# A two-layer decoder trunk on eight cores: the second layer's weights loaded in eight parts each, and a new table of stages

## What was changed

The loads of `sw_w`, `wo1` and `wq` are each cut into eight, one for each 128 rows of the weight (`C = 8`). `sw_w[:, c]` is 640 KB, the others are 512 KB. Each part also waits until ACT has made the diagonal of a given step: `sw_w` steps 76 to 83, `wo1` 84 to 87 and 88 to 91, `wq` 92 to 99. The earlier conditions stay, so a part is issued at the later of the two. The waits for the weights become waits for all eight parts. `BETWEEN` is replaced by another table with the same stages in other places.

```diff
+            def pieces(first, parts, dst, src, loaded):
+                for n, c in enumerate(parts):
+                    sp.wait_ge(diag_ready, first + n + 1)
+                    sp.dma_start(dst[:, c], src[:, c]).then_inc(loaded, 16)
...
             sp.wait_ge(av0_done, UNITS * BLOCKS0)
-            sp.dma_start(sw_w[:], a["sw_w"]).then_inc(sw_w_loaded, 16)
+            pieces(76, range(C), sw_w, a["sw_w"], sw_w_loaded)
             sp.wait_ge(sc_done, QUARTERS * A_BLOCKS)
             sp.dma_start(keys[:], a["keys_mid"]).then_inc(keys_loaded, 16)
             sp.wait_ge(op0_done, QUARTERS * BLOCKS0)
-            sp.dma_start(wo1[:], a["sw_w_o"]).then_inc(wo1_loaded, 16)
+            pieces(84, range(0, 4), wo1, a["sw_w_o"], wo1_loaded)
             sp.wait_ge(x0_ready, BLOCKS0)
             vectors("ln2_0", slice(0, P), ln2_0_loaded)
...
-            sp.wait_ge(rq0_tok_done, QUARTERS * BLOCKS0)
-            sp.dma_start(wq[:], a["pk_wq"][1]).then_inc(wq1_loaded, 16)
...
+            pieces(88, range(4, C), wo1, a["sw_w_o"], wo1_loaded)
             normed("halo", 0)
             vectors("ln1_1", HALVES[0], ln1_1_loaded[0])
+            sp.wait_ge(rq0_tok_done, QUARTERS * BLOCKS0)
+            pieces(92, range(C), wq, a["pk_wq"][1], wq1_loaded)
...
-                pe.wait_ge(sw_w_loaded, 16)
+                pe.wait_ge(sw_w_loaded, 16 * C)
...
     "pe": {
...
-        72: [("turn_exps0", 11)], 75: [("values", 11)], 77: [("turn_first", 4), ("first_queries", 4, 0)],
-        79: [("first_queries", 4, 1)], 82: [("turn_out", 10)], 83: [("turn_out", 11), ("mix", 5)],
...
+        73: [("values", 10)], 77: [("route", 3)], 78: [("turn_exps0", 11), ("turn_first", 4)], 80: [("values", 11)],
+        83: [("turn_out", 10)], 85: [("first_queries", 4, 0), ("first_queries", 4, 1), ("turn_out", 11)],
+        87: [("mix", 5)], 89: [("turn_first", 5)], 90: [("first_queries", 5, 0), ("turn", 0), ("keys_values", 0)],
```

More of the change, by code:

```diff
@@ L63 @@
     "pe": {
[L64 to L74, removed]
@@ new lines @@
+        91: [("first_queries", 5, 1), ("queries", 0, 0), ("queries", 0, 1), ("turn_keys", 0)],
+        92: [("turn_queries", 0)], 96: [("window_scores", 0), ("turn_exps", 0)], 97: [("window_values", 0)],
+        99: [("turn_output", 0)], 100: [("output", 0, 0), ("output", 0, 1), ("queries", 1, 0)],
+        106: [("queries", 1, 1)], 107: [("turn", 1)], 109: [("route_queries", 0, 0)], 112: [("route_queries", 0, 1)],
+        113: [("turn_route_queries", 0)], 114: [("route", 4)], 120: [("turn_queries", 1)], 134: [("turn", 2)],
@@ new lines @@
+        171: [("turn_exps", 2)], 172: [("window_values", 2)],
+        175: [("turn_output", 2), ("output", 2, 0), ("output", 2, 1)], 178: [("turn", 5)],
+        179: [("route_queries", 2, 0)], 180: [("route_queries", 2, 1)],
+        182: [("turn_route_queries", 2), ("route", 6)], 194: [("turn", 6)],
+        195: [("keys_values", 3), ("queries", 3, 0), ("queries", 3, 1)], 197: [("turn_keys", 3), ("turn_queries", 3)],
+        200: [("window_scores", 3)], 202: [("turn_exps", 3)], 204: [("window_values", 3)], 205: [("turn_output", 3)],
@@ L97 @@
+        206: [("output", 3, 0), ("output", 3, 1)],
+        211: [("turn", 7), ("route_queries", 3, 0), ("route_queries", 3, 1)], 212: [("turn_route_queries", 3)],
+        213: [("route", 7)],
     },
     "act": {
-        0: [("copy_exps0", 3)], 1: [("take", 3)], 3: [("head_root", 1)],
-        7: [("route_exp", 0, 1), ("copy_out", 2), ("copy_out", 3), ("exps", 4)],
-        8: [("join_mix", 1), ("copy_exps0", 4)], 9: [("root_first", 1)],
-        13: [("take", 4), ("exps", 5), ("copy_first", 1)], 14: [("copy_exps0", 5), ("repeat_tokens", 1, 0)],
@@ new lines @@
+        19: [("copy_first_queries", 1), ("head_root", 2), ("repeat_tokens", 1, 1)], 20: [("route", 1)],
+        24: [("copy_out", 4)], 26: [("repeat_tokens", 1, 2)],
+        28: [("route_exp", 1, 0), ("copy_out", 5), ("exps", 6), ("repeat_tokens", 1, 3)], 29: [("join_mix", 2)],
+        30: [("copy_exps0", 6)], 31: [("join_sums", 0)], 34: [("take", 6)], 35: [("root_first", 2)],
+        37: [("exps", 7)], 38: [("copy_exps0", 7)], 39: [("route_exp", 1, 1), ("copy_first", 2)], 42: [("take", 7)],
@@ new lines @@
+        68: [("route_exp", 2, 1)], 69: [("head_root", 4), ("copy_first_queries", 3)], 70: [("exps", 10)],
+        71: [("copy_out", 8), ("copy_out", 9)], 72: [("join_sums", 1)], 73: [("join_mix", 4), ("copy_exps0", 10)],
+        74: [("take", 10)], 77: [("exps", 11)], 78: [("root_first", 4)], 79: [("repeat_tokens", 3, 0), ("route", 3)],
+        80: [("copy_exps0", 11), ("repeat_tokens", 3, 1)], 82: [("take", 11), ("head_root", 5), ("copy_first", 4)],
+        83: [("route_exp", 3, 0)], 85: [("copy_out", 10)],
@@ L924, in output @@
                 pe.wait_ge(ot_out, j + 1)
[L925 removed]
+                pe.wait_ge(wo1_loaded, 16 * C)
                 if half == 0:
```

195 lines of the change are left out of this document (94 added, 101 removed).

## What the kernel has to compute

```python
for i in range(2):                       # layer 0: differential attention, layer 1: sliding window
    mix = diff_attention(...) if i == 0 else swa_attention(...)
    x = layer_norm(ALPHA * x + mix, ln1_g[i], ln1_b[i])
    x = layer_norm(ALPHA * x + peer(x, ...), ln2_g[i], ln2_b[i])

def peer(x, w_query, sub_keys, u_emb, v_emb):       # per token and for each of 8 heads:
    q = (x @ w_query).reshape(T, 8, 2, 64)
    sc = einsum('thcd,hcnd->thcn', q, sub_keys)
    s1, i1 = top_k(sc[:, :, 0], 16); s2, i2 = top_k(sc[:, :, 1], 16)
    top_s, pos = top_k(s1[..., None] + s2[..., None, :], 16)      # 16 experts of 16384
    g = softmax(top_s)
    h = gelu(einsum('thkd,td->thk', u_emb[eidx], x))
    return einsum('thk,thkd->td', g * h, v_emb[eidx])
```

## Baseline

| | us |
|---|---|
| median of 3 runs | 1068.7 |
| profiled execution, its own time | 1074.05 |
| its span on the slowest core (core 5) | 1072.2 |
| PE busy | 611.9 |
| DVE busy | 676.3 |
| ACT busy | 465.2 |
| POOL busy | 300.4 |
| DVE waiting for a gather to land (L1449) | 155.0 + 32.4 |
| POOL waiting for PE to free a slot of the ring | 485.5 |

### Profiler output for the unedited kernel

How to read it: one execution, slowest core, us unless ns; L and a number is a source line. 1 busy time by engine, 2 the same in 40 slices (tenths; PEclk the granted TensorE clock), 3 DMA queues, 4 the chain that set the end, 5 groups by cost and what they waited for, 6 DMA issues and landing times.

```text
span 1072.2 us, 15266 instructions; the slowest of 8 cores (1042.3 to 1072.2 us)
## 1 busy us (share of the span) xinstructions
PE 611.9 (57%) x5570; PEld 316.0 (29%) x5570; DVE 676.3 (63%) x1630; ACT 465.2 (43%) x1087; POOL 300.4 (28%) x263
## 2 busy tenths in 40 slices
PE   4999995357547566324347643564366536743332
PEld 3788762123213222112123310331143213310000
DVE  3655214865887977635256679777875588688334
ACT  3665224356366466424144433444443445443122
POOL 0000000334243433303013444334233234444440
PEclk9788886556556576557565755566566657665555
DMA  6437530799999998989985779999999966779994
GB/s 174 145 116 258 185 117 1 235 338 316 337 336 336 340 339 303 333 299 297 332 305 187 288 316 330 332 336 321 336 330 330 348 226 246 265 290 332 340 341 186
DMA packets 46715, 298.17 MB, mean 278 GB/s; under 512 B 8040, under 2 KB 9072, under 8 KB 14768
## 3 DMA queue, kind: packets, MB, share of 16 engines
q0 software_dynamic: 36864, 251.68, 67.7%
q1 hardware_dynamic: 9776, 45.52, 13.1%
HBM read 313.42 MB, written 0.52 MB: 293 GB/s over the span
## 4 chain that ended last, share of the span: by engine, by line
DMA 31%; PE 27%; DVE 20%; ACT 10%; issue 9%; another core or an unknown queue 1%; SPq 1%; POOL 1%; POOLq 0%; DVEq 0%; ACTq 0%
DMA ring<-in_pk_uv,ew_eidx 28%; PE accA L789 6%; DVE ring L1449 5%; PE cb L701 2%; PE cb L932 2%; ACT ew_by_token L1208 2%; DVE accB L1449 2%; ACT ew_gelu L1170 1%; DMA ew_shift<-in_ln 1%; DMA da_x_stage<-in_x_t 1%; ACT L1170 1%; DVE ew_stats L1529 1%; PE cb L948 1%; PE accB L743 1%
## 5 line engine op out<-in xcount | busy, mean ns | idle before, releaser
L582 POOL DMA_INDIRECT ring<-in_pk_uv,ew_eidx x256 | 299.6, 1170 | 747.0 <-PE accA L789 485.5
L789 PE MATMUL accA<-ring,ew_diag 128*32 128x256 f32 x2048 | 237.3, 568 | 295.7 <-ACT ew_diag L1174 287.5
L1449 DVE SCALAR_TENSOR_TENSOR ring<-ring,ew_xrep 128x1024 f32<-128x1024 f32 x192 | 232.4, 1223 | 156.5 <-DMA ring<-in_pk_uv,ew_eidx 155.0
L1170 ACT ACTIVATE ew_gelu<-sel,ew_h 128x32 f32<-128x32 f32 x256 | 81.8, 320 | 315.3 <-DVE ring L1449 237.7
L789 PEld LDWEIGHTS accA<-ring,ew_diag 128*32 128x32 f32 x2048 | 59.4, 136 | 441.7 <-ACT ew_diag L1174 366.1
L1449 DVE SCALAR_TENSOR_TENSOR accB<-ring,ew_xrep 128x1024 f32<-128x1024 f32 x64 | 79.0, 1234 | 36.5 <-DMA ring<-in_pk_uv,ew_eidx 32.4
L1174 ACT ACTIVATE ew_diag<-ew_gelu,ew_gates 128x32 f32<-128x32 f32 x256 | 82.4, 322 | 9.2
L743 PE MATMUL accB<-ew_wq,ew_xTb 128*32 128x256 f32 x384 | 34.3, 527 | 20.8 <-ACT ew_xTb L1102 20.3
L1208 ACT ACTIVATE ew_by_token<-cb 32x256 f32<-32x256 f32 x72 | 27.0, 375 | 43.6 <-PE cb L932 11.8
L1457 DVE TENSOR_TENSOR da_whl<-da_w,da_whl 128x1024 fp32r<-128x1024 f32 x24 | 29.3, 1220 | 19.8 <-ACT da_whl L1018 19.7
L1170 ACT ACT_TABLE_LOAD x32 | 41.1, 1283 | 0.6
(11 more groups left out here) (248 smaller groups left out, 1142.2 us busy)
## 6 DMA issues: line engine op xcount, KB each, us to landing
da_w<-in_da_w SPq DMA_DIRECT2D x24, 512.0 KB, 4.6
ew_sw_w<-in_sw_w SPq DMA_DIRECT2D x1, 5120.0 KB, 23.9
da_wo<-in_da_w_o SPq DMA_DIRECT2D x4, 1024.0 KB, 9.0
ring<-in_pk_uv,ew_eidx POOLq DMA_INDIRECT x256
ew_wo<-in_sw_w_o SPq DMA_DIRECT2D x1, 4096.0 KB, 20.8
ew_wq<-in_pk_wq SPq DMA_DIRECT2D x1, 4096.0 KB
ew_wq<-in_pk_wq SPq DMA_DIRECT2D x1, 3072.0 KB, 13.4
da_x_stage<-in_x_t SPq DMA_DIRECT2D x4, 512.0 KB, 9.9
```

What stands on the lines that cost most here:

```text
L582: pool.indirect_dma_start(out=ring[s % RING], out_offset=None, in_=a["pk_uv"], in_offset=bass.IndirectOffsetOnAxis(ap=eidx[:, m % 2, k:k + ...
L789: pe.matmul(accA[quad, m % 2, 0:D // QUARTERS], diag[:, s % 4], ring[s % RING][:, D:][:, cols], start=(k == 0), stop=(k == STEPS - 1)).the ...
L1170: act.activation(spread[:, s % 4], sel[:], ACT.Gelu, scale=h[:, m % 2, at]).then_inc(gelu_done, 1)
L1449: dve.scalar_tensor_tensor(out=u_times_x, in0=u, scalar=1.0, in1=xrep[:, b], op0=ALU.mult, op1=ALU.mult, accum_out=h[:, b, k:k + 1]).then_ ...
```

## Measured

Run time went down by 1.3%.

The changed kernel took 1058.3 us (median of 8 runs, 1051.2 to 1079.5); the kernel before, on the same chip, 1071.1 (8 runs). The ratio is 0.987, with an interval of 0.982 to 0.992. So the change makes the kernel about 14 us faster, which is less than 2% and more than nothing. The forecast was 1054 us, 14.5 us less than before. The total came out near it; several of the terms behind it did not, so that the agreement is in part luck.

A forecast was written before the change was run, and what follows sets the result against it. Gather DMA transfers were taken as the bound, so only holes (41.4 us) could be won. Terms -5.8 - 5.5 - 5.2 + 2 = -14.5 us gave 1059.5 us for the profiled run, median 1054; eight-in-ten range 1038 to 1076.

The forecast's parts named there:

- case A: The forecast itself: median 1054 us, own range 1046 to 1062, chance 0.42.
- `first_queries` 4, -5.8: Moved to step 85 behind its copy at 82: PE's 18.9 us wait and the 478 to 484 us hole go.
- `norm` 0 to `output` 0, -5.5: Steps let in between the chain's links win 5.5 of 14.6 us of holes, 540 to 592 us; bounds 0 and 12.0.
- "under 20": Sign of being right: POOL's longest stop near step 96 or 97 under 20 us, no 7 us hole after it.
- rival D: `ln2_0` and small tables queue behind four parts of `wo1`; `norm` 0 waits 12.5 us longer; 1080 us, chance 0.12.
- "The forecast is wrong if DVE waits over 15 us": Sign of being wrong: DVE waiting over 15 us for `ln2_0`, where it had waited 13.0.
- `route` 6, -5.2: Two steps earlier, so scores come about 6 us earlier; the 5.2 us wait and 858 us hole go; bounds 0 and -5.2.
- rival B: Holes move: stages waiting at one step (87, 90 and 91, 96) stop PE as before; 1066 us, chance 0.21.
- 420 to 424 us, 0: PE again waits within steps 70 to 71, so nothing is won; bounds +3 and -2.3 us.
- Small parts, +2: Parts of 512 or 640 KB run at 325 GB/s against 339; on 13.6 MB 42 against 40 us.
- "Spreading by itself wins nothing in a full stretch": Loads in eighths win only if bytes come to lie in a hole, as for `wq` at 564 to 592 us.
- Dot 89 "some 10 us earlier": Sign of being right: dot 89 earlier by 5.8 us and by 4.7 us for 1.6 MB of `wo1` coming later.

The follow-up runs named there:

- q4_only: Kernel before with only four table items moved (`first_queries` 4 halves, its join, `copy_out` 11), loads whole; ratio 0.994 to the kernel before.
- vectors_first: Changed kernel with all eight parts of `wo1` issued behind `ln2_0` and the small tables in SP's queue; ratio 0.985 to the kernel before.
- same_as_before: Kernel before run once more, unchanged, as the baseline for profiles; ratio 1.002 to the kernel before.
- new_to_106: Changed kernel with the old table from step 106 on, loads still in eighths; ratio 0.990 to the kernel before.
- parts4: `vectors_first` with each load in four parts instead of eight, issued every second step; 1045.8 us, ratio 0.979 to the kernel before.
- loads_only: Kernel before with its old table and the three loads cut into eighths; ratio 0.995 to the kernel before.

## Looking back

### Why the prediction was right, and where it was not

**The total.** The forecast was 14.5 us; the ratio gives 13.9 (interval 9 to 19), the dots up to 128 give 11.4, and the time of 1058.3 lies in the range of 1046 to 1062 given for case A. That it comes so near is in part luck, as a term that brought nothing is made up for by others. Term by term:

**`first_queries` 4, -5.8: right.** The wait is gone (PE goes into it without one, below), the gap between dots 80 and 88 is gone, and `q4_only` measured the step alone at -6.7 us. What was named as late next, the chain at step 87, is covered: `mix` 5 begins at 475.59 and PE's next weighing comes at 488.35, 12.8 us in which PE frees no slot where 13 were forecast and 18.6 allowed, while 478 to 484 us runs at 309 GB/s.

```profile
463.87 4.44 PE L754 MATMUL accB<-ew_wq,ew_xTb 128*32 128x256 f32 x64
...
475.59 5.40 PE L712 MATMUL cb<-da_wo,da_oT 128*32 128x256 f32 x64 [1.34 <-ACT da_oT L1095]
488.35 2.22 PE L800 MATMUL accA<-ring,ew_diag 128*32 128x256 f32 x16 [7.36 <-ACT ew_diag L1185]
```

**`norm` 0 to `output` 0, -5.5: right in size, wrong in its working.** The missing time between dots 88 and 104 fell by 4.8 us, and the hole behind the stop is 5.4 us, under the 7 that were named. But POOL's longest stop grew to 37.5 us, where "under 20" was to show the step right. The links of the chain behind `ln2_0` now let steps in between, and `wq`, issued from 535 to 558 us, helps to fill 536 to 572 (295 GB/s); against that stands the later `ln2_0`. No run takes these apart. In `vectors_first`, without it, the missing time is 4.9 us instead of 9.7, which would have made the term -9.6.

**`ln2_0` behind the parts (rival D): the mechanism came, its price did not.** "The forecast is wrong if DVE waits over 15 us": it waited 28.4, and the time was still near the forecast. By the medians over the cores it waited 11.9 us longer than in `same_as_before`; D had 12.5. The term was carried at nothing in the sum and at +12 us in D. It cost 4.8 us of missing time by `vectors_first`, 2.6 by the two ratios, whose intervals overlap. The step that failed is the rule for the forecast: it took the wait for the loss. While DVE, PE and POOL stood, the backlog itself (`sw_w`, `wo1`) kept the DMA engines busy 0.95 of the time until 528 us; most of the loss lies in the 8 us behind it, at 109 GB/s, 8 x 227/336 = 5.4 us. D leaned on the packet rule of the Trainium skill ("DMA: Bandwidth & Descriptors", Queues, rings and completion order), by which each DMA engine goes from queue to queue and takes a whole packet from each. The trace agrees on the turns and shows them row by row (736 rows of the loads, 731 of the gathers), so that the shares follow the bytes of a row. The prediction took "half of 336" for the parts' share; it was 125 of 325. And `sw_w` was issued in a group of seven, not five: seven parts from 449.59 to 453.52 us and the last at 459.98, with the same pattern on all eight cores. So it was not in when the vectors were issued at 491.44; its last row went at 497.6.

**`route` 6, -5.2: wrong.** Between dots 184 and 224 both kernels need the same, 129.4 and 129.5 us. The scores do come sooner: block 6's first gather is issued 17.3 us behind dot 184, where it was 18.8 (medians), and the transfers hardly run dry for it. But it waits 6.8 us for its indices, not under 2, and the hole at 858 us has another cause now:

```profile
838.49 1.20 POOL L593 DMA_INDIRECT ring<-in_pk_uv,ew_eidx  x1 [6.83 <-DVE ew_eidx L1392]
...
858.53 0.99 POOL L593 DMA_INDIRECT ring<-in_pk_uv,ew_eidx  x1 [10.61 <-PE accA L800]
```
```profile
844.10 0.48 DVE L1335 MAX8 ew_top<-ew_sc 128x8 f32<-128x128 f32 x2
...
854.06 0.18 DVE L1376 CAST ew_rank<-ew_half_u 128x32 f32<-128x32 uint32 x1
854.37 1.23 DVE L1460 SCALAR_TENSOR_TENSOR accB<-ring,ew_xrep 128x1024 f32<-128x1024 f32 x1
```

The new table puts `route` 6,6 and 6,7 behind step 191, where `route` 6,5, `add_sums` 5 and `moments` 6 stood already. DVE's gap between dots 191 and 192 was 7.1 us and is 10.2, on all eight cores, 1.3 of them waiting on core 3, though the rows of step 192 are there (its dot names no wait). PE waits 10.6 us for the diagonal and frees no slot. A hole moved: the mechanism of rival B, in one place of four. The prediction named steps 87, 90, 91 and 96 for such a meeting and overlooked 191, where `new_to_106`, with the old places, has a gap of 6.7 to 6.8 us.

**420 to 424 us, 0: a gain instead.** The stretch is full now, its bound of -2.3 us. Dot 40 to 72 took 2.4 us less, of which 0.4 MB less to move explain 1.2.

**Small parts, +2: the rate was right, the bytes were too few.** The 325 GB/s read from the loads of 512 KB came out (326 and 323 measured). The rate was charged to the 13.6 MB of the parts alone, and what moves beside them has it too: from 452 to 512 us the changed kernel moved 19.4 MB at 323 GB/s, 60 x 13/336 = 2.3 us, and `wq`'s stretch comes on top. Some 4 us, an estimate from these rates, would have been the better term; the times leave 0 to 4. The prediction also named perhaps 10 us more, an estimate from the rule of the Trainium skill that wants at least 1 MiB in one DMA ("DMA: Bandwidth & Descriptors", Rules for kernel authors). No run here shows that much, but the rates have its direction: 331 GB/s in `parts4`, with 1 to 1.3 MB a part, against 326.

The prediction had also named stretches that fall below 336 GB/s as a sign that it is wrong. They did fall, to 323 and 326, and the time held.

**"Spreading by itself wins nothing in a full stretch": right there, and yet `loads_only` won 0.5%.** It won at the hole of 480 us, which the prediction had given to the table alone.

**Dot 89 "some 10 us earlier"** came 20 us earlier (301.6 us behind dot 0 against 321.7, core 3). The loads had moved 10.0 MB by then and have now moved 4.2: the whole of `wo1`, the keys and a fifth of `sw_w` come behind it. That is no gain, only bytes that are still to move, 5.8 MB or 17 us at 336 GB/s.

Together: of the 10.4 us of missing time that went before dot 128 by the rows, 6.5 lay between dots 80 and 88, 4.8 between 88 and 104, and the other places lost 0.9. The forecast had 5.8 and 5.5 for the two, and 5.2 for a third that brought nothing; without that third it would have been 9.3 us, near the 11.4 of the dots. The ratio, with 9 to 19 us, can't tell these apart. So what the prediction had right in its mechanism is the first place, and what it had right in the second is the size.
